# Experts' rows and results turned by VectorE in squares of quarter rows, down projection with k outermost

## What was changed

Token rows are gathered in four quarters of 256 values: list entries become 4 t + quarter, so that each gather of 128 pieces brings the quarters of 32 tokens, and VectorE's transpose, which turns 32 x 32 squares, gives columns in which partition p holds the values 8 p + j. To make such a list, VectorE spreads the list of tokens over blocks, and TensorE folds it with a constant matrix. Results go back by the same square turn and are stored in four DMAs of quarter rows. Gate-up weights are read as rows 8 p + k, and the host puts the columns 8 p + j of the down weights side by side. The down projection adds up all eight groups of output columns at once in banks 4 to 7, k outermost; ScalarE empties them after the last k. Up to here TensorE turned rows and results.

```diff
+SQ = 32
+QUARTERS = P // SQ
+PIECE = D // QUARTERS
+BLOCKS, BLOCKS_NARROW = CAP // SQ, P // SQ
...
+    k[:, K_BLOCK:K_BLOCK + P // 32] = (i[:, None] // 32) == np.arange(P // 32)
+    k[:, K_QUARTER] = i // 32
+    k[:, K_FOLD:K_FOLD + P] = 4.0 * ((i[:, None] % 32) == (i[None, :] % 32))
...
-        return g.w_gate_up[e].rearrange("(k p) n -> p k n", p=P)[:, :, col:col + 256]
-    return g.w_down[e].rearrange("(k p) n -> p k n", p=P)[:, :, (i - 8) * 256:(i - 7) * 256]
+        return g.w_gate_up[e].rearrange("(p k) n -> p k n", p=P)[:, :, col:col + 256]
+    return g.w_down[e].rearrange("(k p) n -> p k n", p=P)[:, 2 * (i - 8):2 * (i - 7)]
+def w_down_tiles(w_down):
+    return np.ascontiguousarray(w_down.reshape(1, E, FF, P, KT).transpose(0, 1, 2, 4, 3).reshape(1, E, FF, D))
...
-    DOWN = (4, 5)
-    TURN, LIST = 6, 7
+    DOWN = [(4, 0), (4, CAP), (5, 0), (5, CAP), (6, 0), (6, CAP), (7, P), (7, P + CAP)]
+    SPARE, LIST = 6, 7
...
-    def gather(self, pool, x, fill, narrow=False):
-        pool.wait_ge(self.listed, 2 * x + 2)
-        pool.wait_ge(self.turned, fill).then_inc(self.rows_free, 1)
+    def rows_total(self, x, narrow):
         if narrow:
-            pool.indirect_dma_start(out=self.rows_a[:], out_offset=None, in_=self.g.xn_dram,
...
+            return 16 * BLOCKS_NARROW * x + 16 * (BLOCKS_NARROW + NARROW * (BLOCKS - BLOCKS_NARROW))
+        return 16 * BLOCKS * x + 16 * BLOCKS
...
+    def gather(self, pool, x, narrow=False):
+        pool.wait_ge(self.listed, x + 1)
+        pool.wait_ge(self.x_turned, x).then_inc(self.rows_free, 1)
+        for b in range(BLOCKS_NARROW if narrow else BLOCKS):
+            pool.indirect_dma_start(out=self.rows[:, b, :], out_offset=None, in_=self.g.xn_dram.rearrange("t (a n) -> (t a) n", a=QUARTERS),
+                                    in_offset=bass.IndirectOffsetOnAxis(ap=self.list[:, b:b + 1], axis=0)).then_inc(self.rows_in, 16)
+    def pe_list(self, pe, x, kept, narrow=False):
         pe.wait_ge(self.marked, x + 1)
-        pe.wait_ge(self.listed, 2 * x)
+        pe.wait_ge(self.spread, 2 * x)
+        pe.wait_ge(self.yT_kept, kept)
         for width, lo, at in ((P, 0, 0),) if narrow else ((P, 0, 0), (CAP - P, P, 2)):
             for t in range(NT):
                 mm = pe.matmul(self.ps[0:width, self.LIST, at:at + 2], self.mark[:, t, lo:lo + width],
                                self.token[:, 2 * t:2 * t + 2], start=(t == 0), stop=(t == NT - 1))
         mm.then_inc(self.list_summed, 1)
-    def dve_list(self, dve, x, narrow=False, skipped=0):
+    def dve_spread(self, dve, x, narrow=False):
         dve.wait_ge(self.list_summed, x + 1)
-        dve.wait_ge(self.rows_in[0], 16 * x)
+        dve.wait_ge(self.folded, x)
+        block = self.g.k[:, K_BLOCK:K_BLOCK + BLOCKS_NARROW]
+        dve.tensor_tensor(self.spread_a[:], block.unsqueeze(1).to_broadcast([P, 2, BLOCKS_NARROW]),
+                          self.ps[:, self.LIST, 0:2].unsqueeze(2).to_broadcast([P, 2, BLOCKS_NARROW]), ALU.mult).then_inc(self.spread, 2 if narrow else 1)
         if not narrow:
-            dve.wait_ge(self.rows_in[1], 16 * x - 16 * skipped)
...
+            n, more = CAP - P, BLOCKS - BLOCKS_NARROW
+            dve.tensor_tensor(self.spread_b[:], block[0:n, 0:more].unsqueeze(1).to_broadcast([n, 2, more]),
+                              self.ps[0:n, self.LIST, 2:4].unsqueeze(2).to_broadcast([n, 2, more]), ALU.mult).then_inc(self.spread, 1)
+    def pe_fold(self, pe, x, narrow=False):
+        pe.wait_ge(self.spread, 2 * x + 2)
+        pe.wait_ge(self.listed, x)
+        for v in range(2):
+            mm = pe.matmul(self.ps[:, self.LIST, 8:8 + BLOCKS_NARROW], self.fold[:], self.spread_a[:, v], start=(v == 0), stop=(v == 1))
+        for v in range(0 if narrow else 2):
+            mm = pe.matmul(self.ps[:, self.LIST, 8 + BLOCKS_NARROW:8 + BLOCKS], self.fold[0:CAP - P, :], self.spread_b[:, v], start=(v == 0), stop=(v == 1))
+        mm.then_inc(self.folded, 1)
+    def dve_list(self, dve, x, landed, narrow=False):
+        dve.wait_ge(self.folded, x + 1)
+        if landed is not None:
+            dve.wait_ge(self.rows_in, landed)
+        quarter = self.g.k[:, K_QUARTER:K_QUARTER + 1]
+        with self.nc.allow_low_precision(reason="token numbers, summed in float32"):
+            n = BLOCKS_NARROW if narrow else BLOCKS
+            dve.tensor_scalar(self.list[:, 0:n], self.ps[:, self.LIST, 8:8 + n], quarter, None, ALU.add).then_inc(self.listed, 1)
...
-    def pe_turn_x(self, pe, x, fill, q, narrow=False, skipped=0):
...
+    def dve_turn_x(self, dve, x, landed, after, narrow=False):
+        n = BLOCKS_NARROW if narrow else BLOCKS
+        dve.wait_ge(self.rows_in, landed)
+        dve.wait_ge(self.gu_done, after)
+        dve.transpose(self.xT[:, :, 0:n * SQ].rearrange("p j (b s) -> p j b s", s=SQ),
+                      self.rows[:, 0:n, :].rearrange("p b (r j) -> p j b r", r=SQ)).then_inc(self.x_turned, 1)
+    def pe_gate_up(self, pe, m, turned, c, width):
         gate_bank, up_bank = self.GATE_UP[c % 2]
         if c == 0:
-            pe.wait_ge(self.turn_kept, fill_x)
+            pe.wait_ge(self.x_turned, turned)
         pe.wait_ge(self.gu_kept, 16 * m + 4 * c + 4)
         for half, bank in ((0, gate_bank), (1, up_bank)):
             slot = 2 * c + half
...
     def pe_down(self, pe, m, c, width):
-        w = ring_slot(self.g, 8 + c).rearrange("p (k n) -> p k n", k=KT)
-        bank = self.DOWN[c % 2]
+        w = ring_slot(self.g, 8 + c).rearrange("p (k j q) -> p k j q", k=2, j=KT)
         pe.wait_ge(self.g.w_in_ring[8 + c], 16 * m + 16)
-        pe.wait_ge(self.yT_kept, 8 * m + 2 * c + 2)
...
+        if c == 0:
+            pe.wait_ge(self.yT_kept, 8 * m + 4)
+            pe.wait_ge(self.listed, m + 2)
+        pe.wait_ge(self.h_done, 4 * m + c + 1)
+        for i in range(2):
+            k = 2 * c + i
+            for j, (bank, first) in enumerate(self.DOWN):
+                mm = pe.matmul(self.ps[:, bank, first:first + width], w[:, i, j], self.hT[:, k, 0:width],
+                               start=(k == 0 and j % 2 == 0), stop=(k == KT - 1), skip_group_check=True)
         mm.then_inc(self.dn_done, 1)
-    def act_down(self, act, m, e, c):
...
+    def act_down(self, act, m, e):
+        act.wait_ge(self.dn_done, 4 * m + 4)
+        act.wait_ge(self.y_turned, m + 1)
+        for j in (6, 7, 0, 1, 2, 3, 4, 5):
+            bank, first = self.DOWN[j]
+            bias = self.g.b_dn[:, bass.ds(e, 1), j:j + 1].rearrange("p a b -> p (a b)")
+            act.activation(self.yT[:, j, :], self.ps[:, bank, first:first + CAP], ACT.Identity, bias=bias).then_inc(self.yT_kept, 1)
+    def dve_turn_y(self, dve, y, narrow=False):
+        n = BLOCKS_NARROW if narrow else BLOCKS
+        dve.wait_ge(self.yT_kept, 8 * y + 4)
+        dve.wait_ge(self.y_out, 16 * QUARTERS * y + 16)
+        dve.transpose(self.y[:, 0:n, :].rearrange("p b (r j) -> p b j r", r=SQ),
+                      self.yT[:, :, 0:n * SQ].rearrange("p j (b s) -> p b j s", s=SQ)).then_inc(self.y_turned, 1)
+    def store(self, sp, y, region, narrow=False):
+        n = BLOCKS_NARROW if narrow else BLOCKS
+        sp.wait_ge(self.y_turned, y + 1)
+        for a in range(QUARTERS):
+            sp.dma_start(region[0:n * SQ, a * PIECE:(a + 1) * PIECE].rearrange("(b s) r -> s b r", s=SQ),
+                         self.y[a * SQ:(a + 1) * SQ, 0:n, :]).then_inc(self.y_out, 16)
...
+            pool.memset(x.y[:], 0.0).then_inc(x.y_zero, 1)
+            pool.memset(x.yT[:], 0.0).then_inc(x.yT_kept, 4)
+            x.gather(pool, 0)
             with pool.Fori(0, NARROW - 1) as e:
-                x.gather(pool, e + 1, 8 * e + 4)
+                x.gather(pool, e + 1)
             with pool.Fori(NARROW - 1, E) as e:
-                x.gather(pool, e + 1, 8 * e + 4, narrow=True)
+                x.gather(pool, e + 1, narrow=True)
...
-            keep_running(pe, x.ps[:, x.TURN, :], g.k, 1)
...
+            keep_running(pe, x.ps[:, x.SPARE, :], g.k, 1)
+            pe.wait_ge(x.ready, 2)
+            x.pe_list(pe, 0, 4)
+            x.pe_fold(pe, 0)
+            keep_running(pe, x.ps[:, x.SPARE, :], g.k, 8)
+            def one_pass(e, width, narrow_x):
                 for c in range(4):
-                    x.pe_gate_up(pe, e, 8 * e + 4, c, width)
+                    x.pe_gate_up(pe, e, e + 1, c, width)
                     if c == 0:
-                        x.pe_list(pe, e + 1, narrow_x)
-                    x.pe_turn_y(pe, 8 * e + 4, 8 * e + 4, c, narrow_y)
-                for c, turns in DOWN_THEN_TURNS:
+                        x.pe_list(pe, e + 1, 8 * e + 4, narrow_x)
+                    if c == 1:
+                        x.pe_fold(pe, e + 1, narrow_x)
+                for c in range(4):
                     x.pe_down(pe, e, c, width)
-                    for q in turns:
-                        x.pe_turn_x(pe, e + 1, 8 * e + 8, q, narrow_x)
...
```

(167 more changed lines are left out.)

64 lines of the change are left out of this document (15 added, 49 removed).

## The program it belongs to

```python
    xt = xn.reshape(T, D)
    logits = (xt @ w_router + b_router).astype(jnp.float32)
    top_logit, top_e = lax.top_k(logits, TOP_K)
    gates = jax.nn.softmax(top_logit, axis=-1)
    ...
    def expert_block(args):
        xb, e = args
        hgu = xb @ w_gate_up[e] + b_gate_up[e]
        gate, up = jnp.split(hgu, 2, axis=-1)
        gate = jnp.minimum(gate, SWIGLU_LIMIT)
        up = jnp.clip(up, -SWIGLU_LIMIT, SWIGLU_LIMIT)
        act = (up + 1.0) * gate * jax.nn.sigmoid(SWIGLU_ALPHA * gate)
        return act @ w_down[e] + b_down[e]
```

## Baseline

| what | before |
|---|---|
| profiled execution, span | 2562.3 us |
| median of the timed runs | 2565.97 us |
| PE busy | 2497.7 us (97%), 20593 instructions |
| PE weight loads busy | 2270.5 us (89%) |
| DVE busy | 1032.2 us (40%) |
| ACT busy | 617.9 us (24%) |
| POOL busy | 212.9 us (8%) |
| DMA | 528.58 MB, 438616 packets, 407112 under 2 KB |

### Profiler output for the unedited kernel

The page is one execution under the profiler, slowest core; times in us unless marked ns, Lnnn a source line. Parts: engine busy times, 40 slices in busy tenths (PEclk is TensorE's granted clock), DMA queues, the critical chain, the costliest instruction groups (busy, mean ns, idle before and its releaser), DMA issues. The chain is left out here.

```text
span 2562.3 us, 51308 instructions
## 1 busy us (share of the span) xinstructions
PE 2497.7 (97%) x20593; PEld 2270.5 (89%) x20594; DVE 1032.2 (40%) x1894; ACT 617.9 (24%) x1358; POOL 212.9 (8%) x227
## 2 busy tenths in 40 slices
PE   8999999999998999999999999999999999999898
PEld 6787877797446999999999999999999999999776
DVE  4667618725225222223223332334323323232386
ACT  4434323643111111111111111111111111111265
POOL 0000115352000000000000000000000000000130
PEclk9999997999998999999999999999999999999899
DMA  4111220001715766777888888999999999999562
GB/s 150 40 49 58 91 74 19 18 4 35 262 59 180 260 216 227 239 241 258 274 261 274 277 287 285 298 299 288 303 308 301 307 299 303 309 306 307 192 220 75
DMA packets 438616, 528.58 MB, mean 206 GB/s; under 512 B 11892, under 2 KB 407112, under 8 KB 438472
## 3 DMA queue, kind: packets, MB, share of 16 engines
q1 hardware_dynamic: 425672, 481.08, 57.1%
q0 software_dynamic: 12800, 45.36, 5.9%
HBM read 485.77 MB, written 40.63 MB: 205 GB/s over the span
## 5 line engine op out<-in xcount | busy, mean ns | idle before, releaser
L1852 PE MATMUL ex_psum<-ex_xT,weight_ring_a 128*128 128x134 f32 (+14 forms) x7168 | 895.4, 286 | 0.8 <-ACT ex_xT L1838 0.8
L1852 PEld LDWEIGHTS ex_psum<-ex_xT,weight_ring_a 128*128 128x128 f32 x7168 | 883.2, 191 | 1.0 <-issue 1.0
L1892 PE MATMUL ex_psum<-ex_hT,weight_ring_b 128*128 128x134 f32 (+14 forms) x4096 | 521.7, 286 | 0.0
L1892 PEld LDWEIGHTS ex_psum<-ex_hT,weight_ring_b 128*128 128x128 f32 x4096 | 508.2, 191 | 0.0
L1862 DVE TENSOR_SCALAR ex_gate<-ex_psum,bias_gate_up 128x192 f32<-128x192 f32 x256 | 95.0, 413 | 665.5 <-PE ex_psum L1852 665.3
L1866 DVE TENSOR_SCALAR ex_up<-ex_psum,bias_gate_up 128x192 f32<-128x192 f32 x256 | 95.0, 413 | 401.0 <-PE ex_psum L1852 401.0
L1879 ACT ACTIVATE ex_sig<-ex_gate 128x384 f32<-128x384 f32 x128 | 66.9, 523 | 777.0 <-DVE ex_gate L1862 776.8
L1900 ACT ACTIVATE ex_yT<-ex_psum,bias_down 128x192 f32<-128x192 f32 x256 | 93.6, 416 | 522.0 <-PE ex_psum L1892 522.0
L2188 PE MATMUL project_psum<-n_hi,w_in_hi 128*128 128x512 f32 x464 | 187.0, 403 | 2.9 <-DVE n_lo L507 2.9
L2188 PE MATMUL project_psum<-n_hi,w_in_lo 128*128 128x512 f32 x464 | 181.8, 392 | 0.0
L2188 PE MATMUL project_psum<-n_lo,w_in_hi 128*128 128x512 f32 x464 | 181.6, 391 | 0.0
(11 more groups left out here) (350 smaller groups left out, 2741.3 us busy)
## 6 DMA issues: line engine op xcount, KB each, us to landing
weight_ring_a<-in_w_gate_up SPq DMA_DIRECT2D x224, 1024.0 KB, 5.6
weight_ring_b<-in_w_down SPq DMA_DIRECT2D x128, 1024.0 KB, 5.6
weight_ring_b<-in_w_gate_up SPq DMA_DIRECT2D x32, 1024.0 KB, 5.2
y_dram<-ex_y_a SPq DMA_DIRECT2D x33, 512.0 KB, 4.6
w_in_pieces<-in_w_in SPq DMA_DIRECT2D x29, 512.0 KB, 3.7
y_dram<-ex_y_b SPq DMA_DIRECT2D x20, 256.0 KB, 3.7
project_work<-in_x SPq DMA_DIRECT2D x8, 512.0 KB, 6.8
gates_dram<-project_work POOLq DMA_DIRECT2D x16, 256.0 KB, 2.9
```

The source lines that it names most:

```text
L1852: mm = pe.matmul(self.ps[:, bank, i * CAP:i * CAP + width], w[:, k, i * P:(i + 1) * P], self.xT[:, k, 0:width], start=(k == 0), stop=(k == ...
L1892: mm = pe.matmul(self.ps[:, bank, i * CAP:i * CAP + width], w[:, k, i * P:(i + 1) * P], self.hT[:, k, 0:width], start=(k == 0 and i == 0), ...
```

## Measured

Faster: a run takes 2.4% less time than it did.

The changed kernel takes 2504.34 us (median of 4 runs, 2502.77 to 2508.57) against 2566.27 us beside it: a ratio of 0.976, with a 95% interval of 0.9746 to 0.9774, so 62 us less. The profiled executions spanned 2562.3 us before and 2501.0 us after.

A forecast was written before the change was run, and what follows sets the result against it. TensorE was taken to bound the experts' stage: 2566 less 91 us for its turns, plus 3 for the fold, 9 for the start and 1.5 for the end, gave 2488, put down as 2489 us, range 2468 to 2518.

The forecast's parts named there:

- The main cause: Experts' stage: TensorE bounds it, so removing its 840 turns of token rows and results at 0.108 us each saves 91 us.
- VectorE's turns: Each pass: two square turns for VectorE's copies of results, estimated at 1.5 to 2.5 us each, fit in its slack.
- The way to a slower kernel: Every pass: strided square turns over 10 us each empty gate and up banks late; 3 us lost in 32 passes, 2590 us.
- The fold: TensorE, each pass: two or four tiny added matmuls cost about 0.1 us, so 3 us over 33 lists.
- The start: Stage's start: the order of experts, queued behind six gathers and the first turn, brings the second list late; 9 us lost.
- The end: Last results: they cost 1 to 2 us more, since ScalarE empties all eight columns after the last matmul; 1.5 in the sum.
- The DMA: Shorter passes raise its share from 0.94 to about 0.98; some weights may come late, likeliest losing a few us.

## Looking back

### Why the prediction was right, but 15 us too hopeful

The forecast was 2489 us, in a range of 2468 to 2518, with a gain of 77 us; the kernel took 2504.34 us, a gain of 62.

**The main cause holds.** The forecast was that TensorE bounds the experts' stage and that its 840 turns cost 0.108 us each, 91 us. With 800 turns put back on TensorE as dead work, and everything else of the change kept, the kernel took 2589.51 us: 85.2 us more, 0.106 us a turn, and more than the 2566 us of the kernel before. So the gain is TensorE's freed time alone. The down projection with k outermost and the 4 KB rows of its weights added nothing that shows: with the turns put back, wide passes lasted 0.31 us longer than before the change, narrow ones of 128 columns 0.1, about the cost of the fold, and the down projection's matmuls follow one another as closely as before (a 134-column pass spends 14.16 us inside its four down groups, 14.17 before). The Trainium skill, in "VectorE: DVE Perf Modes", section "The three transpose paths", says that TensorE turns a whole 128 x 128 tile into PSUM, VectorE only squares of 32 x 32, into SBUF. The trace agrees: the turns on TensorE wrote `ex_psum` with 128*128 instructions, VectorE's write `ex_xT` and `ex_y`. A turn on TensorE took 0.106 us of the time of the engine that bounds here, VectorE's turns took none of it. The term was still 4 us too large: 816 of the 840 turns lay inside the passes, and at 0.106 us they are 87 us.

**VectorE's turns fit, as forecast.** They were put at 1.5 to 2.5 us: 2.03 us in narrow passes, above the range at 2.96 us in wide ones. They stay off the path; VectorE worked 75 us of 200. The way to a slower kernel, turns of over 10 us that cost 3 us in each of 32 passes, did not come about (on 2489 us it would have given 2585, not the 2590 put down).

**The fold was mis-sized.** Forecast: 0.1 us per pass, 3 us in all. Without the fold of all lists but the first the kernel took 2496.26 us, 8.1 us less: 0.36 us in a wide pass, 0.12 to 0.14 in a narrow one. The fold's small matmuls need weight loads of their own: in a narrow pass with two of them, the next gate-up load starts 0.244 us after the one ahead of them (2019.716 to 2019.960) instead of 0.112, which is the 0.13 us. That the forecast took the fold for 0.1 us in every pass, with two or with four matmuls, was the error.

**The start was mis-sized, and this is the largest miss, 5.3 us against 5.1 for the fold.** Forecast: 9 us, since the computed order of experts, 18.7 us from its beginning to TensorE's second list, is queued behind six gathers and VectorE's first turn. That mechanism is right. With VectorE's first turn moved into the middle of the order the kernel took 2495.83 us, 8.5 us less, and the first pass 65.74 instead of 74.16 us. But the stage's start gave back 14.3 us: 4.2 up to the first gate-up matmul, and 10.1 in pass 0, which lost 7.0 us where every other wide pass won 3.11. Two things made it more than 9. First, the order began later than forecast, at 813.08 instead of near 808: 2.8 us of that because the whole stage began later, the rest because the rows were turned only from 810.23 to 813.15. The 18.7 us came out (813.08 to 831.83), so the second list came 36.7 us after the start of the stage, 11.7 later than before (25.0). Second, the forecast left out TensorE's clock. Behind its waits of 4.6 us for the rows and 6.1 us for the list the granted clock is 0.50, the 1.2 GHz level, from 813.8 to 817.2 and from 831.8 to 837.6, and the matmuls of the first two gate-up groups took 12.34 and 13.12 us where the kernel before needed 10.66 and 10.57. Only the second group's 2.6 us count: 11.7 and 2.6 make the 14.3. The first group's 1.7 us vanish in the wait for the list. With TensorE kept busy until the first rows were turned, the first group's matmuls took 10.56 us at clock 1.00 instead of 12.34, and yet the second group began 37.49 us after the start of the stage as it had without that, and the time stayed within the spread (2502.55 us). The Trainium skill, in "TensorE: Matmul & The Clock Gate", section "Part 1: The HAM clock gate", says that the clock falls to the 1.2 GHz level when the engine has been idle; the trace agrees, with 0.50 after both waits.

**What the forecast did not see: 2.8 us ahead of the stage.** In routing the down bias is now turned in eight small matmuls, and the turns wait 1.41 us for its DMA (0.35 before): the second tile's projection began 3.0 us later than before (671.09 against 668.05), of which 1.1 us was already there at the first tile's addition to h (668.14 against 667.02). This was read from the two traces and not tried by itself, and the start of the stage varies: in five profiled executions of the changed kernel and its variants, with the same code up to there, it lay between 791.56 and 797.14 us, once ahead of the 792.36 before. From the first tile's addition to the start of the stage they took 126.3 to 128.7 us, the one execution before 125.3. So 1 to 3 us look like the change's, beside one execution of the kernel before; it is not shown.

**The end** was put at 1.5 us and came to 0.8 (149.6 us against 148.7; in the profiled executions of the variants 149.3 to 150.7, so its size is not settled). **The DMA** was feared at a share of 0.98 with some weights late; it rose to 0.96 from 0.94, and no pass shows a wait for weights: the 134-column passes 13 to 17 all last 44.92 us, the three of 128 columns 43.30.

The sum with the measured terms: 87 us for the turns inside the passes, less 8.1 for the fold, 14.3 for the start, 2.8 ahead of it and 0.8 at the end, makes 61 us, beside 61.3 between the two profiled executions and 62 between the medians.

### What to carry to other kernels

Where TensorE is full in a stage, each instruction taken from it is worth its own pace, here 0.106 us per 128-column turn, however small its share looks, and the same work cost nothing in the steady passes on VectorE, which worked 75 of 200 us. Count what replaces it in the same way: even two matmuls of four columns cost 0.13 us in each pass. When work moves to another engine, look at that engine's first pass: in a steady loop the turn was hidden, at the start it stood ahead of 18.7 us of other work that TensorE waited for, and moving one instruction won 8.5 us more. And a faster first group won nothing, since the group behind it waited for something else.

### What the runs showed of the hardware

- VectorE's transpose of float32 squares took 2033 ns for 1024 elements per partition and 2960 to 2976 for 1536, with a stride of eight elements on one side: about 1.9 to 2.0 ns per element, against 1.2 for an addition or comparison of 1024 (1.23 us). The Trainium skill, in "Vector Engine (DVE) Microarchitecture Reference", section "The reshape front-end and per-opcode configuration", says that the transpose sustains one element per cycle and lane; the trace does not agree for these, at more per element than an ordinary operation. Whether the stride or the type is the reason was not tried.
- An indirect gather holds GpSimd for 0.95 us and the next follows 1.26 us after it, whether it brings 4 KB rows or 1 KB quarters: six of them spread the first rows over 6.4 us of issue.
- Fewer, longer packets: 359743 instead of 438616, with the same 528.5 MB; in the narrow passes they moved 315 GB/s at a share of 0.96, against 305 at 0.94.
